# Twenty-three slots instead of twenty-one in the weight ring of a decoder layer

### What is the reference?

```python
u = rms_norm(h, norm1_w)
proj = u @ w_in                      # 2048 x 6152
mq, mk, mv, mo, mi, mf, aq, ak, av = split(proj)
hm = mlstm(silu(conv(mq, mk)), mv, soft_cap(mi), soft_cap(mf))   # 4 heads
hm = rms_norm(hm) * sigmoid(mo)
qa, ka = rope(rms_norm(aq)), rope(rms_norm(ak))                   # 8 heads of 128
ha = rms_norm(three dilated causal windows of (qa, ka, av), combined)
h = h + concat(hm, ha) @ w_out       # 2048 x 2048
u2 = rms_norm(h, norm2_w)
h = h + (silu(u2 @ w_gate) * (u2 @ w_up)) @ w_down               # width 5632
```

### Which lines change?

Two slots are added to `raw_b`, which is open from the start; all later slots move up by two in number. The room comes from the constructor's argument for the descriptor reserve, which goes from its default of 16 KB per partition to 1 KB.

```diff
-B_SLOTS = 1
+B_SLOTS = 3
 U_SLOTS = 7
 A_SLOTS = 2
 SLOTS = PIECES + X_SLOTS + B_SLOTS + U_SLOTS + A_SLOTS + 2
...
-    nc = bacc.Bacc("TRN2", target_bir_lowering=False, num_devices=CORES)
+    nc = bacc.Bacc("TRN2", target_bir_lowering=False, num_devices=CORES, dynamic_dma_scratch_size=1024)
```

### What did one profiled run look like?

How to read it: one execution, slowest core, us unless ns; L and a number is a source line. 1 busy time by engine, 2 the same in 40 slices (tenths; PEclk the granted TensorE clock), 3 DMA queues, 4 the chain that set the end, 5 groups by cost and what they waited for, 6 DMA issues and landing times.

```text
span 591.4 us, 7173 instructions; the slowest of 8 cores (563.2 to 591.4 us)
## 1 busy us (share of the span) xinstructions
PE 486.1 (82%) x3096; PEld 276.5 (47%) x3096; DVE 113.4 (19%) x230; ACT 102.6 (17%) x188; POOL 27.0 (5%) x34
## 2 busy tenths in 40 slices
PE   4999999999999999999999666666666576666665
PEld 4899868777887785834433212222122121211121
DVE  3731723264625210021000000000000000000001
ACT  4730533134323221211100000000000000000000
POOL 0450000010001000011000000000000000000000
PEclk9985588788889999999999999999999999999999
DMA  8999999369829999999999999999999999999994
GB/s 221 334 338 346 325 328 349 132 211 340 303 72 282 344 346 342 346 349 311 347 344 349 341 349 330 337 342 342 346 344 331 339 347 342 338 346 337 339 344 176
DMA packets 27695, 186.72 MB, mean 316 GB/s; under 512 B 3216, under 2 KB 3856, under 8 KB 5648
## 3 DMA queue, kind: packets, MB, share of 16 engines
q1 hardware_dynamic: 27584, 186.19, 92.9%
q10 hardware_dynamic: 80, 0.07, 0.0%
HBM read 185.98 MB, written 0.26 MB: 315 GB/s over the span
## 4 chain that ended last, share of the span: by engine, by line
PE 52%; DMA 46%; SPq 1%; issue 0%; DVE 0%; ACT 0%; DVEq 0%
PE bank L790 12%; DMA raw_late<-weights 11%; DMA area_a<-weights 11%; DMA raw_x<-weights 11%; DMA raw<-weights 8%; PE bank L771 7%; PE bank L855 6%; PE bank L772 6%; PE bank L773 6%; DMA raw_own<-weights 5%; PE bank L864 4%; PE bank L805 3%; PE bank L815 3%; PE bank L1069 1%; PE bank L929 1%; PE bank L963 0%
## 5 line engine op out<-in xcount | busy, mean ns | idle before, releaser
L790 PE MATMUL bank<-raw_late,area_c 128*64 128x512 f32 x304 | 73.0, 601 | 31.6 <-DMA raw_late<-weights 31.6
L790 PE MATMUL bank<-raw_x,area_c 128*64 128x512 f32 x232 | 55.7, 601 | 22.2 <-DMA raw_x<-weights 22.2
L790 PEld LDWEIGHTS bank<-raw_late,area_c 128*64 128x64 f32 x304 | 20.3, 136 | 81.8 <-issue 36.3
L1483 DVE COPY area_e<-bank 128x512 f32<-128x512 f32 x11 | 7.6, 692 | 265.3 <-PE bank L790 265.3
L790 PE MATMUL bank<-raw,area_c 128*64 128x512 f32 x168 | 41.2, 601 | 17.6 <-DMA raw<-weights 17.6
L753 ACT ACTIVATE area_e<-bank 128x512 f32<-128x512 f32 x11 | 6.6, 597 | 250.5 <-PE bank L790 250.5
L790 PEld LDWEIGHTS bank<-raw_x,area_c 128*64 128x64 f32 x232 | 15.1, 136 | 56.6 <-DMA raw_x<-weights 29.2
L790 PE MATMUL bank<-area_a,area_c 128*64 128x512 f32 x96 | 24.4, 600 | 12.4 <-DMA area_a<-weights 12.4
L790 PEld LDWEIGHTS bank<-raw,area_c 128*64 128x64 f32 x168 | 10.8, 136 | 43.3 <-issue 27.9
L771 PE MATMUL bank<-w_hi,u_store 128*128 128x512 f32 x64 | 29.5, 461 | 0.0
L772 PE MATMUL bank<-w_lo,u_store 128*128 128x512 f32 x64 | 28.3, 443 | 0.0
(11 more groups left out here) (250 smaller groups left out, 665.0 us busy)
## 6 DMA issues: line engine op xcount, KB each, us to landing
raw_x<-weights SPq DMA_DIRECT2D x50, 1024.0 KB, 25.3
raw_late<-weights SPq DMA_DIRECT2D x45, 1024.0 KB, 32.9
raw<-weights SPq DMA_DIRECT2D x43, 1024.0 KB, 27.8
area_a<-weights SPq DMA_DIRECT2D x16, 1024.0 KB, 32.1
raw_b<-weights SPq DMA_DIRECT2D x10, 1024.0 KB, 23.4
raw_own<-weights SPq DMA_DIRECT2D x7, 1024.0 KB, 32.2
raw_x<-xw SPq DMA_DIRECT2D x7, 324.0 KB, 11.4
area_c<-weights SPq DMA_DIRECT2D x1, 1024.0 KB, 18.0
```

What stands on the lines that cost most here:

```text
L790: mm = pe.matmul(ps[T * k:T * k + T, :], tile(k), w[:, k, :], start=start and T * k >= added, stop=stop, skip_group_check=added > 0)
```

### How fast was the old version?

| | |
|---|---|
| time, median of 2 runs | 593.58 us (593.17 to 593.98) |
| the profiled execution's own time | 593.14 us |
| its span on the slowest core (core 3) | 591.4 us |
| spans of the 8 cores | 563.2 to 591.4 us |
| TensorE busy | 486.1 us, 82% |
| DMA queue of the weights | 186.19 MB, 92.9% of 16 engines' span |
| HBM over the span | 315 GB/s |

### Did it help?

Change in run time: -0.95%.

| | before | after |
|---|---|---|
| time, median | 593.25 us (11 runs) | 588.21 us (12 runs) |
| ratio, 95% interval | | 0.9905, 0.9882 to 0.9928 |
| the profiled execution's own time | 593.14 us | 588.88 us |
| its span on the core shown | 591.4 us (core 3) | 585.9 us (core 0; core 1 took 586.1) |
| DMA queue of the weights, share of the span | 92.9% | 94.0% |

The change made the kernel about 0.95% faster, 5.6 us by the ratio; 587.4 us, the forecast, lies inside the interval (593.25 x 0.9882 to 0.9928 is 586.2 to 589.0 us). The ratio is taken over executions of the fast state alone, the medians in the table over all of them.

What follows compares the result with a forecast made beforehand. On the slowest core, TensorE paces the mixer, where the weight stream stops, and DMA bounds the rest from 185 us. Two pieces ahead save 6.2 us: 593.6 - 6.2 = 587.4 us, range 584.5 to 591.0.

Steps and rivals of the forecast that it cites:

- Two pieces are worth 6.2 us: Mixer stops, core 3: two pieces of 1.049 MB at 340 GB/s, 3.08 us each, fit into the idle DMA time.
- The two stops don't add up: Mixer, 105 to 133 and 160 to 190 us: losses 13.7 and 14.7 us, same two pieces ahead at both, gain 6.2 us.
- The DMA-bound rest passes it on: From 185 us on, DMA at 0.99 and about 340 GB/s: two pieces less remain at 176 us, 6.2 us kept in full.
- The smaller reserve has no price: Descriptor reserve: no issue row belongs to GpSimd, all are SPq or ACTq, so no time was charged.
- So the end is the last stop plus the bytes still to come: Whole kernel, core 3: the last stop, ending near 176 us, plus transfer of the remaining bytes at about 340 GB/s sets the end.
- The sum: End of the slowest core, core 3: 593.6 us less 6.2 us for two pieces, giving 587.4 us.
- The way to slower that was named: Core 3's clock, 90 to 176 us, falls to 0.73: releases 8.2 us later, end about 595.6 us; no separate chance given.

Runs made afterwards that it cites:

- the first experiments: Reserve alone, one slot, both slots open from piece 41, both closed after piece 50, each against the kernel before, first chip: 569.2, 565.6, 565.7, 565.3 us at full clock.

### Why was the prediction right, and where it was too simple?

**The main cause.** Two more slots let the stream of weights be two pieces (2.1 MB) further when its stops in the mixer end, and the rest of the kernel, which runs at the speed of the DMA, ends that much earlier. On two cores of equal mean clock (0.935) DMA had moved 2.1 MB more by 176 us (289 instead of 277 GB/s from the start), nearly all of it in 105 to 133 us (225 instead of 162 GB/s); the release that ends the last stop stayed at 176 us, and the last matmuls began 5.1 us earlier. The kernel went from 593.25 to 588.21 us, ratio 0.9905 (0.9882 to 0.9928).

**Two pieces are worth 6.2 us: right on the slowest core, within the scatter.** Forecast were 1.049 MB a piece at 340 GB/s. Measured were 5.6 us by the ratio and 5.1 us in the two traces; with both slots kept empty until piece 41 cores of mean clock about 0.93 gained 6.3 us (four cores), with both closed after piece 50 4.9 us (three).

**The two stops don't add up: right.** The forecast held that the same two pieces are ahead at both stops. With the slots open only from piece 41 on, the first stop stayed as idle as before (DMA 0.48) and the second took the pieces (164 to 270 GB/s), for the same lead at 176 us and, within the scatter, the same end. Where the trace shows the busier DMA is not what brings the gain; the lead is.

**The DMA-bound rest passes it on: right.** From 185 us to the last weights DMA is at 0.99 or more before and after, at 338 to 340 GB/s. With the slots closed after piece 50 the gain was kept, so the feed-forward part needs no deeper ring.

**The smaller reserve has no price: right.** With 21 slots and the reserve at 1 KB the ratio was 0.9995 (0.9964 to 1.0027) at full clock, and cores near 0.93 ended at 592.0 us against 592.4 of the kernel before. The profile after lists DMAs only from SyncE's and ScalarE's queues. The Trainium skill, "SBUF — State Buffer", section "SBUF size: 192, 224, or 256?", puts 16 KiB per partition down to the descriptor rings of SWDGE, the DMAs whose descriptors GpSimd writes. The run with the small reserve (0.9995) agrees: this kernel has no such DMAs, and nothing was lost by giving the room away.

**"So the end is the last stop plus the bytes still to come": too simple.** This step took the release at 176 us for the only one that counts. With the slots closed after piece 34 the same two pieces are placed ahead of that release, but cores of low clock had 594.7 us where the kernel before has 596.9 and the whole change 589.5. At full clock the trace shows the reason: the pieces right behind the stop wait for slots that come free later (no issue from 158.3 to 169.9 us), and DMA stands idle for 2.0 us on average there. That the same wait took most of the gain at the low clock is argued, as no such core was profiled. By this reading the end is the latest, over all pieces, of release plus the bytes that remain; in the change made, the new slots came free early enough behind the stop (their next three pieces were issued from 181.0 to 188.4 us).

**The sum holds for cores with long stops alone.** The prediction drew it from the slowest core and said nothing of the others. On six cores at full clock the stream of 21 slots stood idle for 1.6 to 6.4 us, 4.2 on average, in 133 to 176 us, instead of some 28 us in two stops. One slot gained 3.4 us there, two gained 3.3 and 3.7 us (kept empty until piece 41, closed after piece 50) and 2.6 us in the change itself, on another chip. The time went by the slowest core, as a rule one of low clock, so this cost the forecast nothing.

**The way to slower that was named**, a lower clock on the slowest core, was not tried by itself. That the releases go with the clock is seen in the kernel before: the last stop ended at 149 us on a core at full clock and at 176 us on the slowest one, and on the chip of the first experiments cores of clock 0.98 and more ended at 569.0 us, cores near 0.93 at 592.4.

### What carries over to other kernels?

In this kernel one more slot in the prefetch ring was worth about the transfer time of one piece, at most the idle time of the stream, and that because the work behind the last stop is bound by the transfers; read the idle time off the core that sets the time. For each stop ask which releases come right behind it, too: slots taken back there kept 2.2 of 7.4 us at the low clock. Before a ring is called as large as memory allows, look whether the kernel uses everything that is reserved: here 15 KB per partition of descriptor room could go at no price (ratio 0.9995).

### What did the runs show of the hardware?

The end of this kernel is set by DMA, and yet the clock granted to TensorE moves it by over 20 us. In the profile before, cores 4 and 5 were granted 1.00 in 112 to 176 us and the other six 0.81, without a break, cores 6 and 7 on the same die as 4 and 5 among them. The two slowest, 2 and 3, had moreover been granted 0.50 and 0.51 (1.00 is 2.4 GHz, 0.50 is 1.2) from 46 to 68 us, where the others had 1.00; TensorE was busy 22 of those 22 us on them. Core 3 before, in 46 to 68 and 112 to 180 us:

```profile
46.00:68.00 22.00, 22.00 (x109) 0.50 1.01 340
112.00:180.00 68.00, 67.20 (x416) 0.81 0.62 210
```

They ended at 589.3 and 591.4 us, the four others at 0.81 at 575.0 to 580.9, cores 4 and 5 at 566.7 and 563.2. At the lower clock the slots come free later (the last stop ends at 176 us on core 3, on cores at full clock at 149 to 155), and DMA stands still meanwhile. At the rate of 340 GB/s that time isn't made up later.

It matters where the low clock lies. In the profile after, cores 4 and 5 had a clock of 0.85 to 0.90 from 280 us on, where the transfers set the pace, and over the span a mean of 0.892 and 0.895, the lowest of the eight. They ended at 572.4 and 572.6 us, over 13 us before core 0 with its mean of 0.935, which had 0.72 in 15 to 90 us where they had 0.95.
